# Moving u ahead of the scores and v, g behind them in the first pass of a hybrid decoder layer

## The diff under test

In each tile of pass 1 TensorE makes u before the scores and v, g after them; ScalarE copies u and the transposed retention before v and the tanh of g. The waits for the buffer that holds the transposed tile follow the instruction that now reads it last. The load of u's piece of w_in goes ahead of that of v and g.

```diff
--- before.py
+++ after.py
@@ -822,12 +822,12 @@
                     if T >= 14:
                         e.wait_ge(p_tgl, T - 13)
                     glu(0, T - 13, 7)
-                vg_1(T)
+                u_1(T)
                 if T >= 1:
                     scores_1(T - 1)
                 if T >= 2:
                     retT_1(T - 2, 4)
-                u_1(T)
+                vg_1(T)
                 if T >= 1:
                     ret_1(T - 1)
                 if T in (1, 2):
@@ -1097,7 +1097,7 @@
                 if T == 0:
                     e.wait_ge(m_A, 4)
                 if T >= 2:
-                    e.wait_ge(r_u, T - 1)
+                    e.wait_ge(r_z, 4 * (T - 1))
                     e.wait_ge(d_hTs[T % 2], 16 * (T // 2))
                 front_hT(T, 5, A1, sh1, hT2[T % 2])
 
@@ -1219,11 +1219,11 @@
                     front_sq(T + 2)
                 if 13 <= T <= 16:
                     tgl_2(T - 13, 7)
+                uT_1(T)
+                if T >= 2:
+                    retT_1(T - 2, 4)
                 vb_1(T)
                 tg_1(T)
-                if T >= 2:
-                    retT_1(T - 2, 4)
-                uT_1(T)
                 if T >= 2:
                     store_ret(T - 2)
                 if T >= 1 and T - 1 != PD:
@@ -1701,7 +1701,7 @@
             assert steps[0] == N_WALL, steps
             for T in range(NT):
                 if T + 1 == PD:
-                    e.wait_ge(r_u, PD - 1)
+                    e.wait_ge(r_z, 4 * (PD - 1))
                     e.wait_ge(d_hTs[PD % 2], 16 * (PD // 2))
                     e.wait_ge(t_CL, 2)
                     hT_dec(PD, 5, htmp, A1, sh1, hT2[PD % 2], 0)
@@ -1947,8 +1947,8 @@
             e.wait_ge(m_cT, 1)
             e.tensor_tensor(out=cTb.rearrange("p a b -> p (a b)"), in0=cTt, in1=cTf, op=MUL).then_inc(m_cT, 1)
             cast_load(e, wQK, w_in, d_wQK, 0, 1024)
+            cast_load(e, wU, w_in, d_wU, 2048, 2560)
             cast_load(e, wVG, w_in, d_wVG, 1024, 2048)
-            cast_load(e, wU, w_in, d_wU, 2048, 2560)
             e.wait_ge(c_ident, 1)
             front_rs(0)
             e.wait_ge(t_dve, N_PW)
@@ -2186,7 +2186,7 @@
             def load_hT(T):
                 n = NT + T
                 if T < 2:
-                    e.wait_ge(r_u, n - 1)
+                    e.wait_ge(r_z, 4 * (n - 1))
                 else:
                     e.wait_ge(p_gs, 2 * (T - 1))
                 e.wait_ge(d_hTs[T % 2], 16 * (T // 2 + 1))
```

## The computation

```python
h = rms_norm(x, norm1_g) * (1 + sc1) + sh1
z = jnp.einsum('bld,de->ble', h, w_in)
q, k, v, g, u, gate_r, gate_s = jnp.split(z, IN_SPLITS, axis=-1)
...
scores = jnp.einsum('bnihd,bnjhd->bnhij', qc, kc) * decay
intra = jnp.einsum('bnhij,bnjhe->bnihe', scores, vc)
kv = jnp.einsum('bnjhd,hj,bnjhe->bnhde', kc, k_out, vc)
...
ret = rms_normalize(ret).reshape(bsz, seq_len, RET_V_W) * jax.nn.silu(g.astype(jnp.float32))
ssm, s_re, s_im = s5(u, s0_re, s0_im, lam_re, lam_im, log_dt, b_re, b_im, c_re, c_im, d_skip)
```

## Where the time went without the edit

| what | value |
|---|---|
| median of 3 runs | 1253.44 us |
| profiled execution's own time | 1258.68 us |
| its span on the slowest core (core 4) | 1257.1 us |
| spans of the 8 cores | 1238.9 to 1257.1 us |
| granted TensorE clock, cores 0 to 3 / 4 to 7 | 0.941 to 0.948 / 0.924 to 0.929 |
| TensorE busy in matmuls | 1062.6 us (85%) |
| VectorE / ScalarE / GpSimd busy | 529.7 / 399.3 / 232.5 us |
| TensorE's share of the chain that ended last | 63% |
| u matmuls (L615), first to last start | 82.0 to 394.0 us |

### One profiled run, no edit

The page is one execution under the profiler, slowest core; times in us unless marked ns, Lnnn a source line. Parts: engine busy times, 40 slices in busy tenths (PEclk is TensorE's granted clock), DMA queues, the critical chain, the costliest instruction groups (busy, mean ns, idle before and its releaser), DMA issues.

```text
span 1257.1 us, 31737 instructions; the slowest of 8 cores (1238.9 to 1257.1 us)
## 1 busy us (share of the span) xinstructions
PE 1062.6 (85%) x12388; PEld 777.7 (62%) x12388; DVE 529.7 (42%) x1028; ACT 399.3 (32%) x878; POOL 232.5 (18%) x249
## 2 busy tenths in 40 slices
PE   0168899858788699999789998699999999999995
PEld 0134566445555577777568886387777777777762
DVE  4876535628377345654334331132232322222232
ACT  1125464555453133444134442021112222111110
POOL 1237413314234123232111130000000000000000
PEclk9978788769788789999899999899999999999998
DMA  9966769939834844433992369622111221221101
GB/s 182 171 149 147 143 127 172 221 83 188 183 93 97 153 107 122 132 102 104 195 212 104 117 142 214 130 80 89 60 60 60 75 87 60 69 68 60 59 27 42
DMA packets 115778, 147.26 MB, mean 117 GB/s; under 512 B 52888, under 2 KB 71832, under 8 KB 115632
## 3 DMA queue, kind: packets, MB, share of 16 engines
q0 software_dynamic: 26608, 45.62, 23.9%
q1 hardware_dynamic: 67616, 90.84, 23.5%
q10 hardware_dynamic: 21408, 8.78, 2.6%
HBM read 152.29 MB, written 38.54 MB: 152 GB/s over the span
## 4 chain that ended last, share of the span: by engine, by line
PE 63%; DMA 11%; DVE 10%; issue 6%; POOL 4%; ACT 2%; SPq 1%; another core or an unknown queue 1%; ACTq 1%; DVEq 1%; POOLq 0%
PE PS L1016 19%; PE PS L1026 17%; PE PS L910 4%; DMA kdd<-arena 4%; PE PS L888 4%; DVE arena L1371 3%; DMA ysd<-arena 3%; PE PS L1040 2%; DMA arena<-ysd 2%; PE PS L585 2%; POOL arena L1922 2%; PE PS L605 2%; PE PS L869 2%; SPq L2171 1%; PE PS L955 1%
## 5 line engine op out<-in xcount | busy, mean ns | idle before, releaser
L1016 PEld LDWEIGHTS PS<-arena 128*128 128x128 bf16 x4352 | 244.2, 98 | 3.3
L1016 PE MATMUL PS<-arena 128*128 128x128 bf16 x4352 | 245.6, 219 | 0.0
L1026 PE MATMUL PS<-arena 128*128 128x512 bf16 x960 | 211.7, 381 | 0.0
L1026 PEld LDWEIGHTS PS<-arena 128*128 128x128 bf16 x960 | 93.9, 98 | 111.2 <-issue 2.7
L1876 DVE TENSOR_TENSOR arena<-PS,arena 128x1024 f32<-128x1024 f32 x17 | 20.8, 1224 | 227.0 <-PE PS L1026 186.8
L1343 ACT ACTIVATE arena<-arena 128x1024 bf16<-128x1024 f32 x17 | 18.0, 1057 | 299.0 <-DVE arena L1879 299.0
L1335 ACT ACTIVATE arena<-PS 128x512 bf16<-128x512 f32 x136 | 77.8, 593 | 110.3 <-PE PS L1016 69.9
L1093 ACT ACTIVATE arena<-PS,arena 128x128 bf16<-128x128 bf16 x256 | 92.6, 472 | 48.4 <-DVE arena L1491 24.6
L2095 POOL TENSOR_TENSOR arena<-arena 128x1 f32<-128x1 f32 x17 | 9.3, 550 | 496.7 <-DVE arena L1883 496.7
L1850 DVE TENSOR_TENSOR arena<-arena 128x512 bf16<-128x512 bf16 x136 | 56.4, 424 | 97.8 <-ACT arena L1335 97.0
L585 PE MATMUL PS<-arena 128*128 128x512 bf16 x272 | 76.6, 445 | 13.8 <-DVE arena L1610 10.1
(11 more groups left out here) (191 smaller groups left out, 1483.4 us busy)
## 6 DMA issues: line engine op xcount, KB each, us to landing
arena<-xin SPq DMA_DIRECT2D x34, 512.0 KB, 5.2
arena<-k_rot SPq DMA_DIRECT2D x17, 512.0 KB, 4.7
x1d<-arena SPq DMA_DIRECT2D x17, 512.0 KB, 3.5
arena<-x1d SPq DMA_DIRECT2D x17, 512.0 KB, 4.7
yout<-arena SPq DMA_DIRECT2D x17, 512.0 KB, 3.0
arena<-w_in POOLq DMA_DIRECT2D x4, 2048.0 KB, 27.6
arena<-w_ada POOLq DMA_DIRECT2D x8, 1024.0 KB, 13.6
arena<-w_up POOLq DMA_DIRECT2D x8, 1024.0 KB, 34.7
```

The costliest lines, as they stand in the source:

```text
L1016: ins = e.matmul(bank(2 + i % 4)[:, fi * 128:(fi + 1) * 128], lhsT=wup[k][:, f * 128:(f + 1) * 128], rhs=hT2[T % 2][:, k, :], start=k == 0 ...
L1026: ins = e.matmul(bank(6 + hf), lhsT=hid2[T % 2][:, f, :], rhs=wdn(f)[:, hf * 512:(hf + 1) * 512], start=i == 0, stop=i == 31)
```

## A guess before measuring

Pass 1 was taken to be bound by TensorE's fixed order. Costs of 7 us (norm), 4 us (scores' waits) and 2 us (start) made 13, less 3 for absorbed slips: 1253.4 + 10, about 1263 us, between 1250 and 1273.

## On the chip

New time over old: 1.0052, so slower.

The changed kernel takes 1260.52 us (median of 11 runs) against 1253.44 us for the kernel before (median of 11). The ratio of the two is 1.0052, with a 95% interval of 1.0036 to 1.0068: slower by about 6.5 us (0.0052 x 1253.44), between 4.5 and 8.5. All ratios here leave out slow executions: in some runs of either kernel the cores of one die had a lower granted clock and took longer (0.87 to 0.89 and 1345.55 us in one run of the changed kernel), and the ratio compares the others.

What follows compares the result with a forecast made beforehand.

Steps and rivals of the forecast that it cites:

- The term for the scores' waits: Two tiles of pass 1: v and g no longer fill the scores' wait for ScalarE's copy; 2 us each, 4 us.
- The term for the gated norm: Pass 1, VectorE: norm of tile T+2 comes behind gating with a later g; 1.2 us in 6 tiles, 7 us.
- The term for the start: Tile 0: v, g and the gated norm follow w_in's last piece; next front from 87.94 to about 90 us, 2 us.
- The 3 us taken off for absorbed slips: Whole sum: 3 us off the 13 us of costs, for slips that other waits absorb.
- The premise that the waits of pass 1 are few: Pass 1, about 60 to 400 us: bound by TensorE's fixed order, with few waits there; no size given.
- The way in which it could have been faster: Mask's five waits (15.8 us): scores 2 us earlier take up to 2 us off each; about 1246 us.

## Afterwards

### Why the prediction was right on the side and near on the size

A slowdown to 1263 us was forecast, between 1250 and 1273 us. The kernel took 1260.5 us, 6.5 us more than before, where 10 had been forecast.

**The main cause.** In tiles 5 and 9 ScalarE is late with the copy of the transposed q and k that the scores need: it is at table copies, in tile 9 after a wait for the tables themselves. So the scores start at a moment that ScalarE sets. Before, TensorE had the 3.6 us of v and g to do until then, and only the 2 us of u behind. The change turned that round. With the new order in these two tiles alone the kernel before was slower by 4.8 us (ratio 1.0038, 1.0023 to 1.0053), and the changed kernel with these two tiles put back was no slower than the kernel before (0.9984, 0.9961 to 1.0006). The cause is shown from both sides. The prediction had this mechanism, but took it for the smaller part.

**The term for the scores' waits** was forecast at 2 us in each of two tiles, 4 us, by the difference of the two lengths. For tile 5 it was undersized: the clock was left out. There the scores started at the same point (12.0 us after the tile's first matmul before, 12.1 after), but the tile grew by 3.8 us against the cores that had the full clock before. Some 1.7 us of it are the exchange of the longer work for the shorter; about 2 more are the clock: on the cores read, the longer wait (4.47 us in place of 2.66) was followed by v and g at a granted clock of 0.60 in place of 1.00, and they took 5.78 us in place of 3.63. The Trainium skill, "TensorE: Matmul & The Clock Gate", section "Part 1: The HAM clock gate", says that the array's clock has only a full and a half level and drops to the lower one when the array idles; this case's traces agree, with 0.58 to 0.72 on the mean of the stretch behind each such wait of tile 5. In tile 9 the work behind the scores ran slowly in either kernel, after waits of 8.6 and 9.6 us on the mean (u took 3.6 us there before, v and g 5.6 after), and from the scores to the next transposes it took 1.9 us more, about the 2 us by which these lengths differ.

**The term for the gated norm** was forecast at 1.2 us in each of 6 tiles, 7 us. The mechanism is as told: in tile 13 the transposes waited 1.28 us for a norm that stood behind the tanh and the gating, and with the norm moved ahead of the gating tile 13 went back from 15.1 to 13.5 us. There were six such waits, too, in tiles 0, 1, 2, 7, 8 and 13, 8.6 us in all on the slowest core, where the kernel before had one of 2.6 us. But most of them fell where later waits absorbed them; what was wrong was to let nearly all count in the time. With the new order in tiles 12 to 16 alone the kernel before was slower by 2.0 us (ratio 1.0016, 1.0002 to 1.0029), and even that isn't the norm's alone. Of these tiles, tile 13 grew by 1.2 us there and tile 16 by as much (22.4 us, 21.2 before), for a reason that the prediction didn't name: the late gating of tile 15 holds up the scan and the gated retention behind it on VectorE, and a matmul of tile 16 waited 2.5 us for that in place of 1.4. With the norm moved ahead in the changed kernel tile 16 still took 22.5 us.

What absorbed the others can be read at two places. In tile 8 the wait was 1.7 us on all cores, but no cost of it is seen. The scores of tile 9 wait for tables that go out to memory at the start of tile 7, once tile 6 has made them, and come back in tiles 8 and 9. From the start of tile 6 to these scores it took 66.7 us before and 66.0 us after the change (8-core means; single cores 63.4 to 69.1), though tile 8 was 1.9 us longer by then. With the norm moved ahead, tile 8 was 2.1 us shorter than in the changed kernel, and tile 9 was 2.1 us longer. In tiles 10 and 11 together the kernel lost 1.9 us, and tile 12 gave 2.6 back: there ScalarE stands in the issue of a store, and so can't do its next work. Before, on core 4, and after, on core 7:

```profile
313.90 9.72 ACTq L1194 DMA_DIRECT2D hTd<-arena  x1
```

```profile
314.78 8.87 ACTq L1194 DMA_DIRECT2D hTd<-arena  x1
```

The issue is over 46.9 to 48.1 us after the first q, k matmul of tile 10 on the 8 cores before, and 45.5 to 48.8 us after the change; whoever comes later merely stands there for less. I take it that the queue was full behind the loads of the gates' weights, which GpSimd issues in tiles 10 and 11; that was not tried.

**The term for the start** was forecast at 2 us. Tile 0 did grow, by 3.0 us, and its transposes waited 2.3 to 2.7 us for the norm on every core; but tiles 1 to 3 took 57.5 us where they had taken 59.3: in tile 2 TensorE waits for the gated retention of tile 0 in either kernel, and that wait fell from 5.7 to 4.2 us. With the start put back the changed kernel was at a ratio of 1.0062 (1.0033 to 1.0091), no better than its 1.0052 as far as can be told.

**The 3 us taken off for absorbed slips** were the right idea, too small for the norm's term. The premise that the waits of pass 1 are few hides why: they were 20 on the slowest core before, but 62 us in all, and such waits are what absorbs a slip. The errors of the terms went opposite ways (the norm too dear, the clock left out), and that the sum came within 4 us of the measured time is in part luck.

**The way in which it could have been faster** was priced at up to 2 us off each of the five waits for the mask, if they come from late scores. The waits for the mask did shrink, from 15.8 us to 5.5 us on the slowest cores, by as much as that asked for, and yet the kernel was slower. For 7.6 us of them, on the mean, stood in tile 12, where VectorE itself waited for a ScalarE held in the store's issue; there the wait changed its name (3.9 us for v's copy, on the mean) and its end was set by that queue. In tile 14 the wait stayed at 3.2 us, since VectorE was busy with other work. In tile 16 it fell from 3.1 to 1.6 us while another, for the gated retention, grew by 1.1 us.

### What to carry to other kernels

Where one engine waits for a second at a fixed moment, put the longer piece of independent work ahead of that wait and the shorter behind it, and price the wait with the clock: where a TensorE wait here grew from 2.7 to 4.4 us, the work behind it slowed on every core. Look at which tiles are special (tables, late copies), since two of 17 tiles brought most of the change here. A slip ahead of a point that a DMA chain or a held queue sets cost nothing that could be seen here, so count only the slips behind the last such point; and when a reordering delays an input, look at what an in-order engine has queued behind its use, here a norm that needed none of it, and a scan.

### What the runs showed of the hardware that was not expected

A wait of TensorE of 4.3 to 4.5 us (tile 5, new order) was followed by 5 to 6 us at a granted clock of 0.58 to 0.72 on all 32 cores of four traces. One of 2.7 us in the same place (old order) left it at 1.00 on 19 of 26 cores and was followed by 0.60 to 0.70 on the other 7, five of them in the one trace with tiles 5 and 9 alone in the old order. Why these cores differ is not known.

A DMA issue on ScalarE's queue that elsewhere takes about 0.3 us held the engine's program for 9.3 to 9.7 us in tile 12 of the kernel before, and for 3.3 to 8.9 us after the change, with its end at about the same time.
